# A mixture-of-experts stage: experts of at most 64 rows multiply whole fp32 weights in two half-width stationary tiles

## The chip, the cores and the metric

The kernel runs on one NeuronCore of a Trainium2 chip. The metric is device time in microseconds, the median of 3 runs.

## The reference

Two layers of a streaming encoder trunk on 256 tokens of width 1024, all in fp32. Layer 0 ends with a dense SwiGLU, layer 1 with a top-2-of-8 expert SwiGLU (width 3584 an expert). The change lies in the latter alone:

```
logits = (xf @ w_router) + b_router
top_logit, top_idx = lax.top_k(logits, TOP_K)
top_w = softmax(top_logit)
# for each expert e, on the tokens that chose it:
out = (silu(xb @ w1[e]) * (xb @ w3[e])) @ w2[e]
# y[token] += out * weight
```

Each expert's weights are 44 MB (w1 and w3 1024x3584, w2 3584x1024), read once however many tokens chose it. The counts of rows are found at run time.

## The kernel before, in words

**Pieces.** All weights stream from HBM through a ring `w_raw` of RING = 6 slots of 1 MiB (128 partitions x 2048 fp32), loaded by SyncE (line 390, `stream` lines 392 to 402). The load of piece i waits until `piece_used` says that piece i - 6 is no longer needed. An expert has 42 pieces: for each of its NP = 7 panels of 512 columns two of kind A (w1), two of B (w3) and two of C (w2); the order is A A B B and then, for panels 1 to 6, A A B B C C with the C of the panel before, and C C at the end (lines 117 to 126). An A or B piece is 4 k-blocks x 512 columns, a C piece 2 k-blocks x 1024.

**The split.** To multiply in one pass each, ScalarE (ACT) rounds a piece to `w_hi` (`round_at`, line 755) and VectorE (DVE) takes the rest, `w_lo = w_raw - w_hi` (`rest_at`, line 1300), both in SPLIT = 3 buffers; DVE's step raises `piece_used`, which frees the raw slot. TensorE (PE) multiplies hi x hi, hi x lo and lo x hi (`product`, lines 1426 to 1428), and raises `split_used` behind each piece.

**An expert on PE** (`expert`, line 1902). The rows of one block (at most 128 tokens, stationary) are multiplied by pieces 0 and 1 (A) and 2 and 3 (B) of panel 0 into banks HW1 and HW3 (`up`, line 1928). Between pieces 1 and 2 the previous expert's result is scattered to the tokens (`scatter_rows`, line 1884). Then a loop of six panels (line 1995): pieces 4, 5 (A), 6 (B), `turn` of the previous panel's gate, 7 (B), 8, 9 (C, `down`, line 1946). Then the last turn, the gather of the next expert's rows (line 2001), and pieces 10 and 11, the last down products. Piece numbers in a loop are those of its first panel, with an offset.

**Kinds of experts**, by count: over 192 rows two blocks; 129 to 192 packed (the second block of 64 rows holds hi in its lower and lo in its upper half); 65 to 128 one block; at most 64 `few`. On PE the last two share the code `expert(1)`. It tests `count > HALF_P` in `down` (line 1950): over 64 rows, lo x hi products are added; for at most 64, `gT_hi` holds gT's high part in columns 0 to 63 and its rest in 64 to 127, and both go as one stationary operand (`packed_product`). The two halves meet in the scatter, through a `place` copied into both halves of the partitions (lines 785 to 789). ACT and DVE have a body of their own for `few` (lines 748 and 1294), with lines 1325 to 1328 writing the rest of gT.

**The end of an expert.** ACT's `tail` (line 834) rounds pieces 12, 13 and 14, which are pieces 0, 1 and 2 of the next expert, while PE makes the last down products, then copies half of the result out of PSUM (line 845). DVE's (line 1376) makes w_lo of 12 and 13, copies the other half (line 1385), then makes w_lo of 14.

**Kept busy.** `stay_busy` (line 1464) multiplies constants where PE has nothing to do.

The attention stage, unchanged, has fp32 products with 64 stationary columns (lines 1540 and 1541), for head h into partitions 0 to 63 or 64 to 127 of bank 7:

```
par, pair = h % 2, h // 2
rows = slice(par * HD, (par + 1) * HD)
MM(ps[rows, 7, pair * SEQ:(pair + 1) * SEQ], proj[:, 0, v], w0, start=True, stop=False)
ins = MM(ps[rows, 7, pair * SEQ + P:(pair + 1) * SEQ], proj[:, 1, v], w1, start=False, stop=True)
```

## Time and profile before

| what | value |
|---|---|
| median of 3 runs | 1780.33 us (1778.4 to 1780.91) |
| span of the profiled execution | 1779.2 us |
| instructions | 21351 |
| DMA over the span | 502.24 MB, mean 282 GB/s |
| w_raw loads of the experts | 336 of 1024 KB |

The profile is of one execution. The span runs from its first to its last instruction; its own time is this span with what little lies around it, and the median of the runs is 1.1 us above it. Busy times of PE are modelled and overlap the next instruction's, so distances between starts say more than lengths. DMA share is the mean busy share of the 16 DMA engines; it can exceed 1 a little, as packets overlap.

### The profile page before, as it was taken

The numbers are of one execution on the slowest core, as the hardware profiler recorded it, in microseconds if no ns is written. First come the engines' busy times: TensorE is split into PE (matmuls) and PEld (weight loads), VectorE is DVE, ScalarE is ACT, GpSimd is POOL, SyncE is SP. The second block draws the span as 40 slices with busy tenths as digits, with TensorE's granted clock in tenths as the row PEclk, the third lists the DMA queues.
The fourth block names the chain that finished last, engine by engine and source line by source line (L and its number), as shares of the span: only waits on it lengthen the run. The fifth ranks groups of instructions, "written<-read, shape, count | busy, mean of one in ns | idle before, by whom it ended". The sixth has DMA issues, their size and how long they took to land.

```text
span 1779.2 us, 21351 instructions
## 1 busy us (share of the span) xinstructions
PE 1695.2 (95%) x7542; PEld 1306.9 (73%) x7543; DVE 1375.4 (77%) x1171; ACT 1026.8 (58%) x823; POOL 36.7 (2%) x40
## 2 busy tenths in 40 slices
PE   5999899999999898999999999999899999999995
PEld 2587758887677766777877778887677777787773
DVE  5686868676786886888888966656488889888887
ACT  1375433433465335777767765454477777777772
POOL 1100010000100000000000000000000000000000
PEclk9999999999999998999999999999999999999998
DMA  9885459774685246999999976666499999999992
GB/s 358 306 319 180 154 180 333 279 260 142 245 295 172 97 175 243 384 377 339 369 329 342 386 285 214 212 213 234 138 371 394 335 378 385 336 370 359 341 379 84
DMA packets 210530, 502.24 MB, mean 282 GB/s; under 512 B 9137, under 2 KB 13409, under 8 KB 210481
## 3 DMA queue, kind: packets, MB, share of 16 engines
q1 hardware_dynamic: 208770, 496.15, 77.5%
q0 software_dynamic: 1712, 5.43, 1.0%
q8 instruction: 32, 0.52, 0.1%
q14 instruction: 16, 0.13, 0.0%
HBM read 500.50 MB, written 1.05 MB: 282 GB/s over the span
## 4 chain that ended last, share of the span: by engine, by line
PE 84%; DVE 9%; issue 4%; DMA 2%; ACT 1%; DVEq 0%; SPq 0%; ACTq 0%
PE ps L1426 20%; PE ps L1428 19%; PE ps L1427 19%; PE ps L1432 5%; PE ps L1433 5%; PE ps L1437 4%; DVE w_lo L1300 3%; PE ps L1880 2%; PE ps L1953 2%; PE ps L1871 2%; PE ps L1925 2%; DMA w_raw<-in_w_mod_mix_dram 1%; DVE gates L1095 1%; DMA w_raw<-in_w_in_dram 1%; PE ps L1488 1%
## 5 line engine op out<-in xcount | busy, mean ns | idle before, releaser
L1300 DVE TENSOR_TENSOR w_lo<-w_raw,w_hi 128x2048 fp32r<-128x2048 f32 x333 | 757.9, 2290 | 197.3 <-ACT w_hi L755 195.4
L755 ACT CAST w_hi<-w_raw 128x2048 fp32r<-128x2048 f32 x333 | 635.9, 1910 | 199.7 <-PE ps L1433 107.3
L1426 PE MATMUL ps<-w_hi,actT_hi 128*128 128x512 f32 (+1 forms) x1464 | 584.2, 399 | 31.7 <-issue 11.2
L1428 PE MATMUL ps<-w_hi,actT_lo 128*128 128x512 f32 (+1 forms) x1464 | 567.3, 387 | 0.0
L1427 PE MATMUL ps<-w_lo,actT_hi 128*128 128x512 f32 (+1 forms) x1464 | 566.8, 387 | 0.0
L1426 PEld LDWEIGHTS ps<-w_hi,actT_hi 128*128 128x128 f32 x1464 | 277.0, 189 | 103.4 <-issue 26.6
L1428 PEld LDWEIGHTS ps<-w_hi,actT_lo 128*128 128x128 f32 x1464 | 276.9, 189 | 57.6
L1427 PEld LDWEIGHTS ps<-w_lo,actT_hi 128*128 128x128 f32 x1464 | 277.5, 190 | 55.2 <-issue 3.3
L878 DVE TENSOR_TENSOR w_lo<-w_raw,w_hi 128x2048 fp32r<-128x2048 f32 x81 | 185.4, 2290 | 91.3 <-ACT w_hi L498 91.0
L498 ACT CAST w_hi<-w_raw 128x2048 fp32r<-128x2048 f32 x81 | 154.5, 1909 | 112.0 <-PE ps L1428 98.8
L1432 PE MATMUL ps<-w_hi,gT_hi 128*128 128x512 f32 x448 | 183.3, 409 | 4.7 <-issue 1.9
L1433 PE MATMUL ps<-w_lo,gT_hi 128*128 128x512 f32 x448 | 177.1, 395 | 0.0
L905 DVE SCALAR_TENSOR_TENSOR mod_acc<-w_raw,c_act,mod_acc 128x512 f32<-128x512 f32 x176 | 120.1, 747 | 10.5 <-DMA w_raw<-in_w_mod_mix_dram 10.5
L1432 PEld LDWEIGHTS ps<-w_hi,gT_hi 128*128 128x128 f32 x448 | 84.1, 188 | 43.7 <-issue 26.3
L1433 PEld LDWEIGHTS ps<-w_lo,gT_hi 128*128 128x128 f32 x448 | 84.2, 188 | 17.6
L1437 PE MATMUL ps<-w_raw,actT_raw 128*128 128x512 f32 x144 | 66.4, 617 | 4.8 <-DMA w_raw<-in_w_in_dram 4.0
L1437 PEld LDWEIGHTS ps<-w_raw,actT_raw 128*128 128x128 f32 x144 | 27.9, 197 | 39.5 <-issue 37.4
L1426 PE MATMUL ps<-w_hi,gT_hi 128*128 128x512 f32 x136 | 54.1, 398 | 2.2 <-DVE gT_hi L1327 2.2
L765 ACT ACTIVATE silu<-ps 128x512 f32<-128x512 f32 x56 | 33.5, 599 | 39.2 <-PE ps L1428 38.9
L1427 PE MATMUL ps<-w_lo,gT_hi 128*128 128x512 f32 x136 | 54.1, 398 | 0.0
L1428 PE MATMUL ps<-w_hi,gT_lo 128*128 128x512 f32 x136 | 53.5, 393 | 0.0
L779 ACT ACTIVATE gT_hi<-ps 128x256 fp32r<-128x256 f32 (+1 forms) x63 | 27.9, 453 | 37.0 <-PE ps L1925 37.0
(249 smaller groups left out, 1283.9 us busy)
## 6 DMA issues: line engine op xcount, KB each, us to landing
w_raw<-in_exp_w_dram SPq DMA_DIRECT2D x336, 1024.0 KB, 5.9
w_raw<-in_ffn_w_dram SPq DMA_DIRECT2D x33, 1024.0 KB, 5.3
w_raw<-in_w_mod_mix_dram SPq DMA_DIRECT2D x24, 1024.0 KB, 9.2
w_raw<-in_w_mod_ffn_dram SPq DMA_DIRECT2D x24, 1024.0 KB, 5.7
w_raw<-in_w_gate_dram SPq DMA_DIRECT2D x24, 1024.0 KB, 6.8
w_raw<-in_w_in_dram SPq DMA_DIRECT2D x14, 1024.0 KB, 6.4
w_raw<-in_w_out_dram SPq DMA_DIRECT2D x8, 1024.0 KB, 5.1
w_raw<-in_w_branch_c_dram SPq DMA_DIRECT2D x4, 1024.0 KB, 5.0
```

Of the source, the lines that this page charges most:

```text
L498: nc.scalar.copy(w_hi[:, j % SPLIT, :], w_raw[:, i % RING, :]).then_inc(split_hi, 1)
L755: nc.scalar.copy(w_hi[:, i % SPLIT, :], w_raw[:, i % RING, :]).then_inc(split_hi, 1)
L878: TTn(w_lo[:, j % SPLIT, :], w_raw[:, i % RING, :], w_hi[:, j % SPLIT, :].bitcast(F32), ALU.subtract).then_inc(piece_used, 1)
L905: ins = STT(acc, w[:, k, n * BANK:(n + 1) * BANK], c_act[:, 2 * (q % 4) + k:2 * (q % 4) + k + 1], acc, ALU.mult, ALU.add)
L1300: TTn(w_lo[:, i % SPLIT, :], w_raw[:, i % RING, :], w_hi[:, i % SPLIT, :].bitcast(F32), ALU.subtract).then_inc(piece_used, 1)
L1426: MM(to, hi, w_h, start=first, stop=False)
L1427: MM(to, hi, w_l, start=False, stop=False)
L1428: return MM(to, lo, w_h, start=False, stop=last)
L1432: MM(to, packed, w_h, start=first, stop=False)
L1433: return MM(to, packed, w_l, start=False, stop=last)
L1437: return MM(to, actT_raw[:, k, t * P:(t + 1) * P], w_raw[:, slot, at * width:(at + 1) * width], start=first, stop=last)
L1871: ins = MM(to, part[:, t, k * P:(k + 1) * P], pick[:, t, b * P:(b + 1) * P], start=t == 0, stop=t == 1)
```

## The change

Experts of at most 64 rows get a body of their own, `few_expert`, on all three engines.
- DVE adds the two parts of the gathered rows to `x_few`, fp32, 64 columns for each of 8 k-blocks.
- PE multiplies pieces 0 to 2, which are split already, in both parts as fp32 (`up_split`), and all others straight from `w_raw` as fp32 (`up_raw`, `down_raw`), as soon as they have landed. Each product of 512 columns is cut in two of 256, or two banks' worth are put in the halves of one bank: one stationary tile of 64 columns writes PSUM partitions 0 to 63, the other 64 to 127.
- silu and gate work on 128 partitions x 256 columns; two transposes a panel take the place of four.
- DVE passes `split_used` on to `piece_used` (`met`) instead of making w_lo. ACT rounds nothing in the panels.
- At the end, pieces 12 to 14 (0 to 2 of the next expert) are rounded and subtracted after the last down product and the copy-out.
- `down` of the other kinds loses the test on the count.

The diff, cut to its core (ACT, DVE and PE in this order):

```diff
@@ -280,6 +281,9 @@
+
+        x_few = silu[:, 1, :].rearrange("p (k q) -> p k q", k=KD)
+        gT_few = gated[:, 1, 0:HALF_N].rearrange("p (c q) -> p c q", c=4)
...
@@ -853,6 +856,51 @@
+def few_expert():
+    loads0, done0 = act.snap(e * EXPERT.landed[0]), act.snap(e * EXPERT.n_split + moe_splits)
+    panel_0 = act.snap(e * NP + moe_panels)
+    def gate_of(a_last, done, panel):
+        act.wait_ge(split_used, done + (a_last + 1 + SPLIT))
+        act.wait_ge(gated_ready, panel)
+        A(silu[:, 0, 0:HALF_N], ps[:, HW1, 0:HALF_N], ACT.Silu).then_inc(silu_ready, 1)
+    def gT_part(turned):
+        act.wait_ge(gT_sent, turned)
+        A(gT_few.rearrange("p (h c) q -> p h c q", h=2),
+          ps[:, HW1, 0:HALF_N].rearrange("p (c h q) -> p h c q", c=2, h=2), ACT.Copy).then_inc(gT_hi_ready, 1)
+    act.sem_inc(xg_hi_ready[1], 1)
+    act.sem_inc(fold_copied, FOLDS)
+    act.sem_inc(place_copied, 1)
+    act.wait_ge(split_hi, done0 + (SPLIT - RAW_PIECES))
+    act.sem_inc(split_hi, EXPERT.n_split - SPLIT)
+    gate_of(1, done0, panel_0)
+    act.wait_ge(place_sent, e + 1)
+    A(place[:, 0, :], ps[:, 0, 0:SEQ], ACT.Copy).then_inc(place_ready, 1)
+    with act.Fori(1, NP) as p:
+        done, at = act.snap(done0 + (p - 1) * PANEL_PIECES), act.snap(panel_0 + p)
+        gate_of(5, done, at)
+        gT_part(at)
+    gT_part(panel_0 + NP)
+    loads6, done6 = act.snap(loads0 + (NP - 2) * 16), act.snap(done0 + (NP - 2) * PANEL_PIECES)
+    def rows_out():
+        act.wait_ge(split_used, done0 + (EXPERT.n_split + SPLIT))
+        A(hbuf[0:HALF_P, 0, BANK:D], ps[HALF_P:P, 0, :], ACT.Copy).then_inc(y_act, 1)
+    with act.If(e < EXPERTS - 1):
+        gathered_rows(0, e + 2, 6)
+        rows_out()
+        for i in (12, 13, 14):
+            round_at(i, loads6, done6)
+    with act.Else():
+        rows_out()
...
@@ -1394,6 +1441,55 @@
+def few_expert():
+    done0, panel_0 = dve.snap(e * EXPERT.n_split + moe_splits), dve.snap(e * NP + moe_panels)
+    def met(i, done):
+        dve.wait_ge(split_used, done + (i + 1 + SPLIT))
+        dve.sem_inc(piece_used, 1)
+    def gate_of(b_last, done, panel):
+        met(b_last, done)
+        dve.wait_ge(silu_ready, panel + 1)
+        TTn(gated[:, 0, 0:HALF_N], silu[:, 0, 0:HALF_N], ps[:, HW3, 0:HALF_N], ALU.mult).then_inc(gated_ready, 1)
+    dve.sem_inc(xg_lo_ready[1], 1)
+    dve.sem_inc(fold_added, FOLDS)
+    dve.sem_inc(gT_lo_ready, NP)
+    dve.wait_ge(xg_hi_ready[0], e + 1)
+    dve.wait_ge(xg_lo_ready[0], e + 1)
+    TTn(x_few, actT_hi[:, :, 0:HALF_P].bitcast(F32), actT_lo[:, :, 0:HALF_P].bitcast(F32), ALU.add).then_inc(packed_ready, 1)
+    with dve.If(e > 0):
+        add_rows(e)
+    nc.vector.memset(hbuf[HALF_P:P, 0, :], 0.0)
+    gate_of(3, done0, panel_0)
+    pick_tokens(e + 1)
+    with dve.Fori(1, NP) as p:
+        done, at = dve.snap(done0 + (p - 1) * PANEL_PIECES), dve.snap(panel_0 + p)
+        for i in (4, 5, 6):
+            met(i, done)
+        gate_of(7, done, at)
+        for i in (8, 9):
+            met(i, done)
+    done6 = dve.snap(done0 + (NP - 2) * PANEL_PIECES)
+    def rows_out():
+        for i in (10, 11):
+            met(i, done6)
+        nc.vector.tensor_copy(hbuf[0:HALF_P, 0, 0:BANK], ps[0:HALF_P, 0, :]).then_inc(y_dve, 1)
+    with dve.If(e < EXPERTS - 1):
+        gathered_rows(0, e + 2, 2)
+        rows_out()
+        for i in (12, 13, 14):
+            rest_at(i, done6)
+    with dve.Else():
+        rows_out()
...
@@ -1946,16 +2043,11 @@
         pe.wait_ge(piece_used, done + (i + 1 + RING))
-        if blocks == 1:
-            with pe.If(count > HALF_P):
-                for c in range(2):
-                    for n in range(2):
-                        MM(bank(n), gT_lo[:, 0, 2 * h + c, :], split_piece(i, c, n * BANK, D)[0], start=False, stop=False)
         for b in range(blocks):
             for c in range(2):
                 k = 2 * h + c
                 for n in range(2):
-                    ins = (packed_product if blocks == 1 else multiply(b))(bank(2 * b + n), gT_hi[:, b, k, :], gT_lo[:, b, k, :], *split_piece(i, c, n * BANK, D),
+                    ins = multiply(b)(bank(2 * b + n), gT_hi[:, b, k, :], gT_lo[:, b, k, :], *split_piece(i, c, n * BANK, D),
                                       False, closes and k == 3)
         ins.then_inc(split_used, 1)
 
@@ -2005,6 +2097,94 @@
+def few_expert():
+    loads0, done0 = pe.snap(e * EXPERT.landed[0]), pe.snap(e * EXPERT.n_split + (MOD0.n_used + LAYER_PIECES + MIX.n_used))
+    panel_0 = pe.snap(e * NP + len(DENSE_PANELS))
+    def half(to, h, n=BANK):
+        return ps[h * HALF_P:(h + 1) * HALF_P, to, 0:n]
+    def up_split(i, kind, h):
+        pe.wait_ge(piece_used, done0 + (i + 1 + RING))
+        to = {"A": HW1, "B": HW3}[kind]
+        for k in range(4 * h, 4 * h + 4):
+            for w_part in (w_hi, w_lo):
+                for c in range(2):
+                    at = k % 4 * BANK + c * HALF_N
+                    ins = MM(half(to, c, HALF_N), x_few[:, k, :], w_part[:, i % SPLIT, at:at + HALF_N].bitcast(F32),
+                             start=k == 0 and w_part is w_hi, stop=k == KD - 1 and w_part is w_lo)
+        ins.then_inc(split_used, 1)
+    def landed(i, loads):
+        pe.wait_ge(raw_loaded[i % RING], loads + (moe_loads[i % RING] + (i // RING + 1) * 16))
+    def up_raw(i, kind, h, loads):
+        landed(i, loads)
+        to = {"A": HW1, "B": HW3}[kind]
+        for k in range(4 * h, 4 * h + 4):
+            for c in range(2):
+                at = k % 4 * BANK + c * HALF_N
+                ins = MM(half(to, c, HALF_N), x_few[:, k, :], w_raw[:, i % RING, at:at + HALF_N],
+                         start=k == 0, stop=k == KD - 1)
+        ins.then_inc(split_used, 1)
+    def down_raw(i, h, loads, closes=False):
+        landed(i, loads)
+        for c in range(2):
+            for n in range(2):
+                at = c * D + n * BANK
+                ins = MM(half(0, n), gT_few[:, 2 * h + c, :], w_raw[:, i % RING, at:at + BANK],
+                         start=False, stop=closes and c == 1)
+        ins.then_inc(split_used, 1)
+    def turn(gates):
+        pe.wait_ge(gated_ready, gates)
+        for c in range(2):
+            ins = TR(ps[:, HW1, c * P:(c + 1) * P], gated[:, 0, c * P:(c + 1) * P], ident)
+        ins.then_inc(gT_sent, 1)
+    pe.wait_ge(packed_ready, e + 1)
+    up_split(0, "A", 0)
+    up_split(1, "A", 1)
+    with pe.If(e > 0):
+        scatter_rows(e)
+    up_split(2, "B", 0)
+    pe.wait_ge(added, e * 4 + 4)
+    for t in range(TT):
+        ins = TR(ps[:, 0, t * P:(t + 1) * P], pick_w[:, t, 0:P], ident)
+    ins.then_inc(place_sent, 1)
+    up_raw(3, "B", 1, loads0)
+    pe.wait_ge(place_ready, e + 1)
+    MM(bank(0), zeros[:, 0:P], zeros[:, :], start=True, stop=False)
+    with pe.Fori(1, NP) as p:
+        loads, at = pe.snap(loads0 + (p - 1) * 16), pe.snap(panel_0 + p)
+        pe.wait_ge(silu_ready, at)
+        up_raw(4, "A", 0, loads)
+        up_raw(5, "A", 1, loads)
+        pe.wait_ge(gated_ready, at)
+        up_raw(6, "B", 0, loads)
+        pe.wait_ge(silu_ready, at + 1)
+        turn(at)
+        up_raw(7, "B", 1, loads)
+        pe.wait_ge(gT_hi_ready, at)
+        down_raw(8, 0, loads)
+        down_raw(9, 1, loads)
+    turn(panel_0 + NP)
+    with pe.If(e < EXPERTS - 1):
+        pe.wait_ge(pick_ready, e + 2)
+        gather(0, e + 2, 6, 2)
+    with pe.Else():
+        stay_busy(3, 6)
+    pe.wait_ge(gT_hi_ready, panel_0 + NP)
+    loads6 = pe.snap(loads0 + (NP - 2) * 16)
+    down_raw(10, 0, loads6)
+    down_raw(11, 1, loads6, closes=True)
```

## Rows read from the trace of the kernel before

**Rows 1.** The page: busy time and instructions of each engine.
```profile
PE 1695.2 (95%) x7542; PEld 1306.9 (73%) x7543; DVE 1375.4 (77%) x1171; ACT 1026.8 (58%) x823; POOL 36.7 (2%) x40
```

**Rows 2.** Source line 1327, the small row of the experts of at most 64 rows.
```profile
L1327 DVE TENSOR_TENSOR gT_hi<-ps,gT_hi x42: 415/418/422, 699.0 to 1751.8; 128x256 fp32r<-128x256 f32 x42
```

**Rows 3.** Windows, one an expert: busy PE, PEld, DVE, ACT, POOL, clock, DMA share, GB/s.
```profile
674.00:793.50 119.50, 116.66 (x512) 91.75 (x513) 98.72 (x59) 87.69 (x60) 0.00 (x0) 0.97 0.92 338
793.50:921.40 127.90, 127.90 (x577) 102.45 (x577) 109.66 (x67) 91.70 (x62) 0.00 (x0) 1.00 0.99 357
921.40:1041.40 120.00, 117.06 (x521) 91.17 (x521) 105.53 (x66) 90.11 (x62) 0.00 (x0) 1.00 0.97 355
1041.40:1254.00 212.60, 209.00 (x945) 168.99 (x944) 128.32 (x96) 106.15 (x91) 0.00 (x0) 1.00 0.64 215
1264.00:1389.00 125.00, 122.04 (x528) 93.84 (x529) 101.38 (x63) 86.48 (x59) 0.00 (x0) 0.99 0.89 326
1389.00:1509.00 120.00, 117.05 (x521) 91.08 (x520) 106.13 (x66) 90.38 (x63) 0.00 (x0) 1.00 0.99 364
1509.00:1637.00 128.00, 128.00 (x578) 102.49 (x577) 109.76 (x67) 91.69 (x62) 1.04 (x2) 1.00 0.99 356
1637.00:1757.00 120.00, 116.44 (x495) 88.39 (x493) 102.28 (x65) 85.98 (x60) 0.00 (x0) 1.00 0.85 315
```

**Rows 4.** Windows of shorter stretches; the last lies in the sixth expert's panel loop.
```profile
14.00:41.00 27.00, 20.88 (x60) 10.12 (x58) 17.05 (x25) 2.23 (x4) 0.00 (x0) 1.00 1.03 409
674.00:680.00 6.00, 6.00 (x14) 4.74 (x15) 0.00 (x0) 1.76 (x2) 0.00 (x0) 0.50 0.01 3
1264.00:1267.10 3.10, 3.06 (x7) 2.48 (x8) 0.00 (x0) 0.00 (x0) 0.00 (x0) 0.50 0.00 0
1420.00:1500.00 80.00, 77.26 (x335) 60.05 (x336) 71.66 (x45) 60.12 (x40) 0.00 (x0) 1.00 1.03 382
```

**Rows 5.** DMA issues, 1420 to 1500 us.
```profile
w_raw<-in_exp_w_dram SPq DMA_DIRECT2D x30, 1024.0 KB, 7.6
```

**Rows 6.** DMA issues, 1272 to 1283 us, where each load is alone.
```profile
w_raw<-in_exp_w_dram SPq DMA_DIRECT2D x2, 1024.0 KB, 5.0
```

**Rows 7.** Timeline of PE, the transposes of two panels of the first expert.
```profile
713.09 0.60 PE L1925 MATMUL ps<-cst,gated 128*128 128x128 f32 x4
...
729.39 0.60 PE L1925 MATMUL ps<-cst,gated 128*128 128x128 f32 x4
```

**Rows 8.** Waits in the sixth expert's panel loop, 1420 to 1500 us.
```profile
PEld ps L1426 <- DVE w_lo L1300: 4.2, 5, 0.9
```

**Rows 9.** Timeline of PE around the end of the fifth expert.
```profile
1383.44 1.95 PE L1871 MATMUL ps<-pick,h_lo 128*128 128x128 f32 x16
...
1394.51 3.60 PE L1880 MATMUL ps<-hbuf,place 128*128 128x512 f32 x8
```

**Rows 10.** Timeline of PE, 522 to 524 us: start, length, then the instructions merged.
```profile
522.24 0.66 PE L1540 MATMUL ps<-z_sb,proj 128*64 128x256 f32 x4
522.73 0.40 PE L1541 MATMUL ps<-z_sb,proj 128*64 128x128 f32 x4
522.94 0.65 PE L1540 MATMUL ps<-z_sb,proj 128*64 128x256 f32 x4
523.38 0.44 PE L1541 MATMUL ps<-z_sb,proj 128*64 128x128 f32 x4
```

**Rows 11.** Timeline of ACT, then DVE, around the end of the fifth expert.
```profile
1387.36 3.78 ACT L755 CAST w_hi<-w_raw 128x2048 fp32r<-128x2048 f32 x2 [2.35 <-PE ps L1433]
...
1391.03 0.60 ACT L845 ACTIVATE hbuf<-ps 128x512 f32<-128x512 f32 x1
...
1391.51 0.68 DVE L1385 COPY hbuf<-ps 128x512 f32<-128x512 f32 x1
...
1392.11 2.28 DVE L1300 TENSOR_TENSOR w_lo<-w_raw,w_hi 128x2048 fp32r<-128x2048 f32 x1
```

**Rows 12.** Timeline of DVE at the end of the seventh expert.
```profile
1639.11 2.28 DVE L1300 TENSOR_TENSOR w_lo<-w_raw,w_hi 128x2048 fp32r<-128x2048 f32 x1
```

More of the change, by code:

```diff
@@ L183 @@
 HALF_P = P // 2
+HALF_N = BANK // 2
 FOLDS = 2 * len(EXPERT_PANELS)
@@ L777, in gT_part @@
                                 for b in range(blocks):
-                                    n = HALF_P if few or b and packed else P
+                                    n = HALF_P if b and packed else P
                                     ins = A(gT_hi[:, b, :, 0:n], ps[:, HW1 + 2 * b, :].rearrange("p (c q) -> p c q", q=P)[:, :, 0:n], ACT.Copy)
@@ L864, in _ @@
                             with act.Else():
-                                expert(1, few=True)
+                                few_expert()
                     for t in range(TT):
@@ L1405, in _ @@
                             with dve.Else():
-                                expert(1, few=True)
+                                few_expert()
                     add_rows(EXPERTS)
@@ L2019, in _ @@
                             pe.sem_inc(gathered_lo[1], 1)
-                            expert(1)
+                            with pe.If(count > HALF_P):
+                                expert(1)
+                            with pe.Else():
+                                few_expert()
                         nc.regs_mov(rows_reg, count)
```

35 lines of the change are left out of this document (17 added, 18 removed).

## The prediction

> **What bounds the kernel now.** I read the page first: TensorE (PE) is busy 95% of the span [rows 1], which invites the thought that fewer or cheaper products must pay. But the share is an average, so I looked next for the part that the change touches. Line 1327 ran 42 times, 7 panels each [rows 2]; it also serves the one packed expert (7 of them), so five experts have at most 64 rows. The windows by expert place them: the first, third, fifth, sixth and eighth. The fourth is packed, the second and seventh have 65 to 128 rows. The edges are the first product of an expert and its last down product [rows 3]. Few experts cost 119.5 to 125.0 us each, about 604 us together.
>
> The third thing to see is at the end of the rows: in the third and sixth expert DMA moves 355 and 364 GB/s at a share of 0.97 and 0.99, while PE works too [rows 3]. In the panel loop alone it is 382 GB/s at a share of 1.03 [rows 4], and a load takes 7.6 us from issue to landing [rows 5] against 5.0 us when it is alone [rows 6]: loads queue there. 1.049 MB at 382 GB/s is 2.745 us a piece, 16.5 us for the six of a panel. PE turns over a panel in 16.3 us [rows 7]. So two limits lie within 1% of each other. The waits show only the first: PE's weight loads lose 0.8 us a panel to w_lo [rows 8], and no wait for a landing. **A faster PE meets the DMA at once; the loop can give back nearly nothing.** What is left is the 4.7 us by which 120 us exceeds 42 pieces x 2.745 = 115.3 us, and it lies at the seams between experts.
>
> **PE in the new loop.** Each fp32 product is two instructions in the trace: one of 512 columns costs 0.43 us (8 in 3.60, less the 0.17 of the last one's tail) [rows 9], so one of 256 costs 0.215. Do the two half-width tiles overlap? This kernel shows it: line 1540 and line 1541 multiply fp32 with 64 stationary columns into the lower and upper half of one bank, eight instructions of 256 columns and eight of 128. One after another they need 8 x 0.215 + 8 x 0.108 = 2.58 us; they ran from 522.24 to 523.82, 1.3 us of it before the last one's tail [rows 10]. They overlap fully. A raw up piece is 4 k x 2 tiles x 2 = 16 instructions of 256 columns, two at a time: 1.72 us. A raw down piece, 8 of 512 columns: 1.72 us. A split up piece (0 to 2), both parts: 32, 3.44 us. A panel is 6 x 1.72 + two transposes 0.3 + two changes of tile shape 0.2 = 10.8 us, against 16.3 now. The 16.5 us of its loads then set the pace: +0.1 us a panel at worst, 0 taken, since the measured 2.745 is in the sums below anyhow.
>
> The Trainium skill (TensorE: Matmul & The Clock Gate, Part 3) gives 2.38 times for three column tiles, 0.79 of full overlap. By that, as an estimate, a panel would be 13.7 us, still hidden, and the split pieces at a seam 2.7 us longer, 14 us over five experts. Lines 1540 and 1541 show full overlap [rows 10], so the sum doesn't use it.
>
> **What ACT and DVE give up** in the loop (the roundings, the subtractions, gT_lo) is hidden behind the DMA and worth 0. The new DVE step that only passes split_used on to piece_used makes a slot free after PE rather than after DVE: in the loop this is 1.9 us after landing, with five more loads queued (13 us), so it costs 0. SP issues the same 336 loads. Silu and gate at 256 columns are shorter and off the path.
>
> **The seams.** Here the change moves work. Before, w_lo of the next expert's pieces 0 and 1 is made ahead of the end, and PE goes on without a pause. Now ACT first waits for the last down product, copies out (0.60), and only then rounds piece 0 (1.9, half of 3.78); DVE then makes three w_lo at 2.23 each (6.7) [rows 11]. Call the end of the last down product 0.
> - Few to few (the sixth expert): 0.2 + 0.6 + 1.9 + 6.7 + the sum x_few 0.7 (128x512, by the 0.68 of the copy-out [rows 11]) + 0.4 for semaphores = 10.5 us until PE starts, where it was 0.
> - Then, until slot 3 is free: three split pieces 10.3, scatter 3.4 [rows 9], turned places 0.3, raw piece 3 1.7, changes of shape and signals 0.8: 16.5 us.
> - Where the stage and the fifth expert start after a pause, the granted clock was 0.50 for the first 6.0 and 3.1 us of work [rows 4]: 3.0 and 1.5 us lost. I take 2.2 for the new pauses.
> - Slot 3 comes free at 29.2. All six slots were full by then (slots 0 to 2 reload by about 20), so DMA stands idle. Load 9 lands 5.0 us later [rows 6], at 34.2. Pieces 10 to 39 follow at the DMA's pace: 30 x 2.745 = 82.4. From the landing of 39: down 1.9, transposes 0.3, gather 3.7 (two of 1.95 less the tails) [rows 9], two down pieces 3.4: 9.3. Sum 125.9 against 120.0 [rows 3]: **+5.9**.
> - After a 65-to-128 expert (third, eighth): its w_lo are made early; the last ends at 1641.39 [rows 12], 4.4 us after the end, x_few to 5.3. 5.3 + 16.5 + 2.2 + 5.0 + 82.4 + 9.3 = 120.7 against 120.0: +0.7; the eighth has three filler products (2.6) in place of the gather, as before, so its load-bound end is 1.1 shorter: -0.4.
> - After the packed one (fifth): PE starts at 1264, as before. 16.5 + 3.4 for the second block's scatter + 1.5 of clock + 5.0 + 82.4 + 9.3 = 118.1 against 125.0: **-6.9**.
> - The first: 16.5 - 3.4 (no scatter) + 3.0 + 5.0 + 82.4 + 9.3 = 112.8 against 119.5: **-6.7**.
> - The second and seventh are paced by PE (busy 127.9 of 127.9). They now start when w_lo of piece 0 is done, 0.2 + 0.6 + 1.9 + 2.2 + 0.3 = 5.2 us late, plus 2.0 of clock, less 1.0 for the branch on the count taken out of 14 down steps (no row prices it; between 0 and 2.0): +6.2 each, **+12.4**.
> - The fourth (packed) waits on ACT for its second block of rows; two more roundings, 3.8 [rows 11], now stand before that copy, and 2.0 of clock: **+5.8**.
>
> Sum: 5.9 + 0.7 - 0.4 - 6.9 - 6.7 + 12.4 + 5.8 = +10.8 us. The profiled execution spans 1779.2 us, 1.1 under the median of 1780.33; on the median the forecast is 1791.1. No row shows the clock after a 10 us pause; its bounds are 0 and 3.0 us at each of the six new pauses (-13 to +5). The cost of a piece is bounded by 2.56 us (the 409 GB/s of the opening stage [rows 4]) and 2.77 us (the 379 GB/s that a slightly poorer 80 us would give): -27 to +4.
>
> **Rivals.**
> 1. The clock stays up at the seams, because the pauses end sooner than I sum them: all 13 us of clock return, and 1778 is left, 1775 if each pause is also half a microsecond shorter. For: the 1.00 of most experts' windows [rows 3]. Against: the fifth's half clock follows a pause of some 6 us (10.0 less the gather), shorter than 10.5 [rows 3, 4]. Chance 0.16.
> 2. Loads go faster once ACT and DVE no longer read and write every piece: at the 409 GB/s of the opening stage, 30 x 0.18 x 5 = 27 us less, 1764. Against: the share was 1.03 in both stretches [rows 4], so 382 is what busy DMA engines give for these pieces. Chance 0.10. The Trainium skill (DMA: Bandwidth & Descriptors, Bandwidth) puts 16 MB at 425 GB/s; by that figure it would be an estimated 1750; no stretch here reaches it.
> 3. Entering other code costs PE time: few experts now have a body of their own. Between the packed expert's end and the fifth's start lie 10.0 us [rows 3], only 3.7 of them the gather. If up to 4 us of such a delay adds at each of the four new changes of body, instead of hiding in the pauses of 5 us that are there anyway, +16: 1807. Chance 0.15.
> 4. In the loop the tiles don't overlap, or PE, busy 0.66 of the time, is granted half its clock. A panel is then 64 x 0.215 + 16 x 0.43 + 0.4 = 21.1 us, over the 16.5 of the loads; six panels 28 more, split and last pieces some 15 more, five times: +215 and up, near 2010. It decides from 16.5 us of PE a panel. Against: the overlap seen [rows 10], and the clock of 1.00 from 14 to 41 us with PE busy 20.88 of 27 us between loads [rows 4]. Chance 0.07.
> 5. The change doesn't act (no such experts): line 1327's count speaks against it [rows 2]; 1780, chance 0.02.
>
> **How the numbers follow.** The forecast, 1784 to 1803, has 0.48, and 0.02 is left for nothing named. A measurement here can tell about 0.2% (3.6 us) from no change. Faster: all of 2, two thirds of 1 and a little of the forecast's spread, 0.24. Same: the rest of 1, rival 5 and the low edge of the forecast, 0.14. Slower: 0.62. The range, 1764 to 1811, takes in the bounds of clock and loads and rivals 1 to 3; it leaves out 4 and half of the tails, under 2 in 10.
>
> **What would show it.** Right: in the loop PE waits for landings, about 1 us a piece, and periods stay at 16.2 to 16.6 us at a clock of 1.00; at a few expert's end PE stands 5 to 11 us, then a clock of 0.50; DMA idles some 11 us before load 9; the first and fifth experts become shorter, the second, fourth, sixth and seventh longer. Wrong: a panel period under 16.0 (rival 2) or over 17 (rival 4), no half clock at the seams (rival 1), or PE pauses above 11 us with w_lo long done (rival 3).

## The result, and the profile after

The changed kernel takes 1793.72 us (median of 4 runs, 1791.77 to 1794.21) against 1779.7 for the kernel before beside it: a ratio of 1.0074, 95% interval 1.006 to 1.0089. It is slower by 14.0 us as the medians stand, by 13.2 as the ratio has it. The profiled execution spans 1792.2 us, which is 13.0 over the span of before, and this is the difference that the traces can account for.

The page of the changed kernel: the span, PE's busy row, and the raw products of the few experts with PE's idle time ahead of them. They answer to [rows 1].

```profile
span 1792.2 us, 22136 instructions
...
PE 1595.7 (89%) x8267; PEld 1098.1 (61%) x8268; DVE 929.4 (52%) x951; ACT 645.0 (36%) x618; POOL 36.7 (2%) x40
...
L2130 PE MATMUL ps<-w_raw,silu 128*64 128x256 f32 x2000 | 238.8, 384 | 54.0 <-DMA w_raw<-in_exp_w_dram 53.9
...
L2140 PE MATMUL ps<-w_raw,gated 128*64 128x512 f32 x560 | 133.1, 601 | 29.4 <-DMA w_raw<-in_exp_w_dram 29.4
```

PE works 100 us less than before, and waits 53.9 + 29.4 us for landings of w_raw. That is the story of the loop: the work is gone, and a wait stands where most of it was.

The windows, one an expert, in the columns of [rows 3], each from the last down product before it (or the first product of its own after a longer break) to its own last one:

```profile
678.70:789.00 110.30, 93.91 (x657) 48.05 (x657) 5.35 (x12) 8.06 (x17) 0.00 (x0) 0.97 0.88 333
789.00:922.70 133.70, 128.89 (x578) 103.55 (x576) 112.17 (x68) 95.02 (x63) 0.00 (x0) 0.99 1.02 369
922.70:1042.50 119.80, 97.55 (x666) 49.29 (x665) 14.05 (x21) 10.46 (x19) 0.00 (x0) 0.97 0.86 325
1042.50:1262.30 219.80, 212.80 (x946) 172.12 (x945) 130.62 (x97) 109.45 (x92) 0.00 (x0) 0.98 0.67 224
1275.00:1391.70 116.70, 99.90 (x673) 50.31 (x673) 9.01 (x17) 8.06 (x17) 0.00 (x0) 0.99 0.84 314
1391.70:1517.30 125.60, 97.83 (x667) 49.32 (x665) 17.17 (x22) 14.14 (x21) 0.00 (x0) 0.95 0.94 354
1517.30:1651.90 134.60, 129.79 (x578) 104.25 (x576) 112.13 (x68) 95.02 (x63) 1.05 (x2) 0.97 1.01 364
1651.90:1769.40 117.50, 95.51 (x640) 46.13 (x639) 12.88 (x20) 9.43 (x18) 0.00 (x0) 0.99 0.86 322
```

Against the lengths in [rows 3]: first -9.2, second +5.8, third -0.2, fourth +7.2, fifth -8.3, sixth +5.6, seventh +6.6, eighth -2.5. The stage's first product comes at 678.7 and not 674.0 (+4.7), the stretch from the fourth to the fifth is 12.7 us and not 10.0 (+2.7), and what follows the eighth is 0.6 longer: +13.0. (Of this 0.6, some 0.5 comes from rounded edges: the last down product ends 22.5 us before the span's end in the kernel before and 22.6 here.)

Two shorter windows, the first products of the sixth expert and 64 us of its panel loop, to be held against [rows 4]:

```profile
1402.50:1408.10 5.60, 5.59 (x26) 3.22 (x28) 0.00 (x0) 0.00 (x0) 0.00 (x0) 0.50 1.06 388
1440.00:1504.00 64.00, 48.28 (x334) 22.06 (x332) 1.68 (x4) 3.06 (x8) 0.00 (x0) 1.00 1.04 394
```

In the loop DMA moves 394 GB/s at a share of 1.04, and the clock is 1.00. The loads of the stretch of [rows 5] now take 13.7 us to land, since some five are on their way at a time:

```profile
w_raw<-in_exp_w_dram SPq DMA_DIRECT2D x33, 1024.0 KB, 13.7
```

In these views `x_few` goes by the name of the buffer that it lies in, `silu`. PE around the starts of experts (timeline; in brackets the idle time ahead, and what ended it): the first, the second, the fourth, the fifth, then three rows of the seam between the fifth and the sixth, which answer to [rows 9]:

```profile
678.72 1.12 PE L2116 MATMUL ps<-w_hi,silu 128*64 128x256 f32 x4 [14.50 <-issue]
...
793.89 0.79 PE L1522 MATMUL ps<-w_hi,actT_hi 128*128 128x512 f32 x1 [4.81 <-DVE w_lo L1345]
...
1051.13 0.79 PE L1522 MATMUL ps<-w_hi,actT_hi 128*128 128x512 f32 x1 [4.79 <-ACT actT_hi L745]
...
1275.00 1.12 PE L2116 MATMUL ps<-w_hi,silu 128*64 128x256 f32 x4 [9.00 <-issue]
...
1388.19 3.65 PE L2140 MATMUL ps<-w_raw,gated 128*64 128x512 f32 x16
1402.51 1.12 PE L2116 MATMUL ps<-w_hi,silu 128*64 128x256 f32 x4 [10.67 <-DVE silu L1464]
...
1412.31 3.70 PE L1976 MATMUL ps<-hbuf,place 128*128 128x512 f32 x8
```

And what ACT and DVE do at that seam, against [rows 11]:

```profile
1391.89 0.59 ACT L894 ACTIVATE hbuf<-ps 64x512 f32<-64x512 f32 x1 [4.36 <-PE ps L2140]
1392.38 3.69 ACT L756 CAST w_hi<-w_raw 128x2048 fp32r<-128x2048 f32 x2
1397.07 1.90 ACT L756 CAST w_hi<-w_raw 128x2048 fp32r<-128x2048 f32 x1 [1.00 <-DMA w_raw<-in_exp_w_dram]
...
1392.00 0.68 DVE L1483 COPY hbuf<-ps 64x512 f32<-64x512 f32 x1 [2.48 <-PE ps L2140]
1394.30 4.50 DVE L1345 TENSOR_TENSOR w_lo<-w_raw,w_hi 128x2048 fp32r<-128x2048 f32 x2 [1.62 <-ACT w_hi L756]
1399.00 2.29 DVE L1345 TENSOR_TENSOR w_lo<-w_raw,w_hi 128x2048 fp32r<-128x2048 f32 x1 [0.20 <-ACT w_hi L756]
1401.67 0.69 DVE L1464 TENSOR_TENSOR silu<-actT_hi,actT_lo 128x512 f32<-128x512 f32 x1 [0.38 <-issue]
```

The last down product ends at 1391.8. ACT copies out (0.59) and rounds pieces 0, 1 (3.69) and, after 1.00 us of waiting for its landing, piece 2; DVE makes three w_lo and then x_few, 1401.67 to 1402.36; PE starts at 1402.51, 10.67 us after it stopped, and at a clock of 0.50 for the first 5.6 us.

Here x_few ends the pause. At the stage's start and before the fifth expert it doesn't. DVE there, to be held against PE's starts at 678.72 and 1275.00:

```profile
672.59 0.69 DVE L1464 TENSOR_TENSOR silu<-actT_hi,actT_lo 128x512 f32<-128x512 f32 x1 [6.74 <-issue]
...
1268.96 0.69 DVE L1464 TENSOR_TENSOR silu<-actT_hi,actT_lo 128x512 f32<-128x512 f32 x1
```

The last input of the first product is there 5.4 us before it starts, both times. In the kernel before the gathered rows were there 3.6 us (fifth) and 4.4 us (first) ahead.

### The profile page after: what moved, and what is told of

Its sections match the earlier page's. It is cut to its first block, busy times and chain, and to the rows that moved or that the text cites. A ratio compares the mean times of both kernels' runs of the same rounds, so it can differ in the third digit from the quotient of the medians.

```text
span 1792.2 us, 22136 instructions
## 1 busy us (share of the span) xinstructions
PE 1595.7 (89%) x8267; PEld 1098.1 (61%) x8268; DVE 929.4 (52%) x951; ACT 645.0 (36%) x618; POOL 36.7 (2%) x40
## 4 chain that ended last, share of the span: by engine, by line
PE 68%; DMA 20%; DVE 6%; issue 3%; ACT 2%; SPq 1%; DVEq 0%; ACTq 0%
DMA w_raw<-in_exp_w_dram 19%; PE ps L1522 14%; PE ps L1524 13%; PE ps L1523 13%; PE ps L2140 4%; PE ps L1533 4%; PE ps L2116 4%; PE ps L2130 3%; PE ps L1528 2%; PE ps L1529 2%; PE ps L1976 2%; DMA w_raw<-in_w_mod_mix_dram 1%; PE ps L1967 1%; ACT w_hi L756 1%; DVE w_lo L926 1%
## 5 line engine op out<-in xcount | busy, mean ns | idle before, releaser
L1522 PE MATMUL ps<-w_hi,actT_hi 128*128 128x512 f32 (+1 forms) x904 | 359.2, 397 | 23.3 <-DVE w_lo L1345 9.6
L1345 DVE TENSOR_TENSOR w_lo<-w_raw,w_hi 128x2048 fp32r<-128x2048 f32 x138 | 315.5, 2291 | 119.9 <-ACT w_hi L756 117.9
L1524 PE MATMUL ps<-w_hi,actT_lo 128*128 128x512 f32 (+1 forms) x904 | 349.7, 387 | 0.0
L1523 PE MATMUL ps<-w_lo,actT_hi 128*128 128x512 f32 (+1 forms) x904 | 349.5, 387 | 0.0
L756 ACT CAST w_hi<-w_raw 128x2048 fp32r<-128x2048 f32 x138 | 262.6, 1908 | 112.5 <-PE ps L1529 62.9
L2130 PE MATMUL ps<-w_raw,silu 128*64 128x256 f32 x2000 | 238.8, 384 | 54.0 <-DMA w_raw<-in_exp_w_dram 53.9
L926 DVE TENSOR_TENSOR w_lo<-w_raw,w_hi 128x2048 fp32r<-128x2048 f32 x81 | 185.3, 2289 | 91.7 <-ACT w_hi L502 91.5
L2130 PEld LDWEIGHTS ps<-w_raw,silu 128*64 128x64 f32 x2000 | 134.8, 136 | 158.1 <-DMA w_raw<-in_exp_w_dram 95.0
L502 ACT CAST w_hi<-w_raw 128x2048 fp32r<-128x2048 f32 x81 | 154.5, 1908 | 113.0 <-PE ps L1524 98.9
L2140 PE MATMUL ps<-w_raw,gated 128*64 128x512 f32 x560 | 133.1, 601 | 29.4 <-DMA w_raw<-in_exp_w_dram 29.4
L1522 PE MATMUL ps<-w_hi,gT_hi 128*128 128x512 f32 x248 | 99.9, 403 | 2.2 <-DVE gT_hi L1374 2.2
L1523 PE MATMUL ps<-w_lo,gT_hi 128*128 128x512 f32 x248 | 98.8, 398 | 0.0
```

The source lines that it names most:

```text
L502: nc.scalar.copy(w_hi[:, j % SPLIT, :], w_raw[:, i % RING, :]).then_inc(split_hi, 1)
L756: nc.scalar.copy(w_hi[:, i % SPLIT, :], w_raw[:, i % RING, :]).then_inc(split_hi, 1)
L926: TTn(w_lo[:, j % SPLIT, :], w_raw[:, i % RING, :], w_hi[:, j % SPLIT, :].bitcast(F32), ALU.subtract).then_inc(piece_used, 1)
L1345: TTn(w_lo[:, i % SPLIT, :], w_raw[:, i % RING, :], w_hi[:, i % SPLIT, :].bitcast(F32), ALU.subtract).then_inc(piece_used, 1)
L1522: MM(to, hi, w_h, start=first, stop=False)
L1523: MM(to, hi, w_l, start=False, stop=False)
```

## The experiments

Differences are told against the changed kernel's 1793.7. Lengths of experts in experiments run from one ACT copy-out of the last down products to the next. Behind the second and the seventh expert this copy comes some 1.8 us after the product, since a rounding stands before it, so this scale differs by as much from the windows above. On it the changed kernel's second to eighth experts take 135.5, 118.0, 219.9, 129.4, 125.5, 136.4 and 115.7 us.

**Is the seam on the path?** In the few expert's tail on ACT:

```diff
 rows_out()
+for n in range(2):
+    nc.scalar.copy(w_hi[:, 0, :], w_hi[:, 1, :].bitcast(F32)).then_inc(spare_a, 1)
+    act.wait_ge(spare_a, e * 2 + (n + 1))
 for i in (12, 13, 14):
     round_at(i, loads6, done6)
```

> The changed kernel, with two more copies of 128x2048 on ACT (1.9 us each) between a few expert's copy-out and its rounding of the next expert's piece 0. Theory (the seam lies on the path one for one): 3.8 us at each of the four ends of a few expert that has a successor, +15 us, near 1809; the PE pauses of 10.7 and 4.8 us become 14.5 and 8.6. Rival (the seam is slack, because the loads set the end of an expert anyway): within 3 us of 1793.7.

Measured 1809.57 us, ratio 1.0163 (1.0148 to 1.0179): +15.9, where 15 was expected. PE at the sixth expert's start:

```profile
1415.79 1.12 PE L2121 MATMUL ps<-w_hi,silu 128*64 128x256 f32 x4 [13.92 <-DVE silu L1469]
```

The pause grew by 3.3 us here (the 1.00 us for the landing of piece 2 took up part of the 3.8), and from 4.8 to 8.8 before the second and fourth expert. A microsecond put into the seam costs a microsecond. Whether one taken out comes back this run can't say; the kernels with unsplit pieces below can.

**Do the two tiles work at the same time?**

```diff
-for c in range(2):
-    at = k % 4 * BANK + c * HALF_N
-    ins = MM(half(to, c, HALF_N), x_few[:, k, :], w_raw[:, i % RING, at:at + HALF_N], ...)
+at = k % 4 * BANK
+ins = MM(half(to, 0), x_few[:, k, :], w_raw[:, i % RING, at:at + BANK], ...)
...
-ins = MM(half(0, n), gT_few[:, 2 * h + c, :], ...)
+ins = MM(half(n, 0), gT_few[:, 2 * h + c, :], ...)
```

with silu, gate and transposes to match.

> The changed kernel, with the unsplit fp32 products in one stationary tile of 64 columns over all 512 columns of the weights (lower rows of PSUM only), instead of two tiles of 256 columns side by side. Theory (the two tiles run at the same time, and without that PE is the bound): a panel takes 6 x 3.44 + 0.5 = 21 us of PE against 16.0 of loads, 5 x 6 x 5 = 150 us, and the split and last pieces some 15 us in each of five experts: near 2015. Rival (the loads hide this too, or one tile runs twice as fast for it): below 1830.

Measured 2073.18 us, ratio 1.1644 (1.1623 to 1.1666). The rival falls. PE in a panel of the first expert, one tile, then the window over it:

```profile
740.42 7.03 PE L2137 MATMUL ps<-w_raw,gated 128*64 128x512 f32 x16
747.28 10.46 PE L2127 MATMUL ps<-w_raw,silu 128*64 128x512 f32 x24
757.68 0.66 PE L2145 MATMUL ps<-cst,gated 128*128 128x128 f32 x4
758.26 3.65 PE L2127 MATMUL ps<-w_raw,silu 128*64 128x512 f32 x8
```

```profile
740.00:800.00 60.00, 60.00 (x146) 19.29 (x144) 2.04 (x3) 2.54 (x5) 0.00 (x0) 1.00 0.88 293
```

PE is busy 60.00 of 60 us. 24 instructions of 512 columns (three pieces) take 10.46 us, 0.436 each, and 16 of them 7.03. One piece is 8 of them, 3.5 us. In the changed kernel one piece in two tiles is the next row: 16 instructions of 256 columns, 8 + 8 side by side, in 1.95 us, of which 0.22 is the last one's tail; one after another they would need 3.4.

```profile
750.45 1.95 PE L2130 MATMUL ps<-w_raw,silu 128*64 128x256 f32 x16 [0.77 <-DMA w_raw<-in_exp_w_dram]
```

Two tiles overlap fully, as [rows 10] had it. The Trainium skill (TensorE: Matmul & The Clock Gate, Part 3) measures 2.38 times for three column tiles of 32; no run here has three, and for two of 64 the factor is 2.0. My sum for this kernel, 2015, was 58 us short: I had compared six panels of 21 us with six of 16. But a few expert of the changed kernel comes to its loop with slots full and passes it in 89 us (125.6 less 10.7 of pause, 2.8 of clock, 15.8 of first pieces and scatter, and 7.4 of gather and last pieces), so 40 us are lost there and not 30.

**Why are the loads faster than in my sum?** I had read 2.745 us a piece off the loop of before. First, the work of ACT and DVE put back without its waits (ACT copies w_hi to w_hi, DVE subtracts w_lo from w_lo, six each a panel; code as in the first experiment, with a semaphore of its own):

> The changed kernel, with the six roundings and six subtractions of a panel put back as bare SBUF work: ACT copies w_hi to w_hi and DVE subtracts w_lo from w_lo, 128x2048 each, nothing in the panel loop waits for them but ACT and DVE themselves. Theory (the loads got faster, 2.745 to 2.66 us a piece, because ACT and DVE no longer read and write every piece): the piece goes back to 2.74, 30 x 0.08 x 5 = +12 us, near 1806. Rival (the steadier release of the slots, or the raw buffer's reads, made the loads faster): piece stays at 2.66, within 3 us of 1793.7.

Measured 1827.73 us, ratio 1.0254 (1.0226 to 1.0281), 34 us slower and not 12. Between the landings of loads 9 and 39 the five few experts lose 13.8 us, much as the theory has it, but 24 us more are lost behind load 39, where gate and gather now wait for copies and subtractions. This kernel also gives every slot back behind a subtraction, and its clock falls in three of the five loops. So each part by itself. ACT's copies alone:

> The changed kernel, with ACT's six copies of 128x2048 a panel put back as bare SBUF work, DVE left as it is, so that slots are given back at once and issue to landing should stay near 13.7 us. Theory 1 (the work of ACT and DVE on SBUF slows the loads): landings show gaps of 3 us and more again, the panel of loads goes from 15.97 towards 16.3 us, 0.2 to 0.3 x 30 = 6 to 9 us, near 1801. Theory 2 (the 2.745 us of the kernel before was the pace at which its slots came free, and the loads can always do 2.66): the panel stays at 15.97, within 3 us of 1793.7.

Measured 1801.77 us, ratio 1.0121 (1.0105 to 1.0137). And the late release alone:

```diff
-for i in (4, 5, 6):
-    met(i, done)
-gate_of(7, done, at)
+for i in (4, 5, 6):
+    met(i, done, 2)
+gate_of(7, done, at, 2)
```

`gate_of` also gives slot 7 back behind its product here and no longer before it, and this product now comes after piece 8.

> The changed kernel, with the slots of pieces 4 to 7 of each panel of a few expert given back one or two pieces later than they are free (no work added, nothing else waits). Theory (the loads got faster because slots come free at once after landing and up to five loads queue, so no DMA engine runs dry): issue to landing falls from 13.7 to about 8 us, and the mean piece goes from 2.66 back to 2.70 or more, 30 x 0.04 x 5 = +6 us or more, near 1800. Rival (the work of ACT and DVE on every piece slowed the loads): piece stays 2.66, within 3 us of 1793.7.

Measured 1810.9 us, ratio 1.0169 (1.0154 to 1.0184). Windows in the panel loops (last two columns: DMA share and GB/s), first both kinds of work, then ACT's alone in the fifth and the sixth expert, then the late release:

```profile
1460.00:1520.00 60.00, 48.53 (x336) 23.96 (x334) 52.00 (x27) 48.24 (x32) 0.00 (x0) 0.94 1.03 384
```

```profile
1310.00:1374.00 64.00, 50.07 (x348) 23.85 (x350) 1.69 (x4) 54.27 (x37) 0.00 (x0) 1.00 1.04 393
1440.00:1504.00 64.00, 53.34 (x352) 25.83 (x350) 1.69 (x4) 50.42 (x34) 0.00 (x0) 0.90 1.03 385
```

```profile
1455.00:1519.00 64.00, 48.13 (x328) 22.02 (x329) 1.68 (x4) 3.07 (x8) 0.00 (x0) 1.00 1.04 394
```

Neither ACT's copies by themselves nor the late release lower the steady rate. It is 394 or 395 GB/s in all five loops of the late kernel, and 393 or 394 in three of five with ACT's copies; in the third and the sixth, where the clock fell to 0.92 and 0.90, it is 387 and 385 (in the eighth the clock fell to 0.92 as well, at 394). Both kinds of work together run at 380 to 384 in the last four loops, at a clock of 0.94 in two of them and 1.00 in the other two. But these are means. Here are the last 18 loads of the third expert's loop with both kinds of work, then two windows of the kernel before, in the first expert's loop and the third's:

```profile
996.00:1043.00 47.00, 35.96 (x248) 16.18 (x244) 40.91 (x21) 34.52 (x24) 0.00 (x0) 1.00 1.04 395
```

```profile
732.00:764.00 32.00, 30.92 (x135) 23.79 (x134) 28.16 (x16) 23.82 (x17) 0.00 (x0) 1.00 1.04 393
940.00:1020.00 80.00, 77.25 (x335) 59.62 (x334) 71.17 (x40) 60.74 (x40) 0.00 (x0) 1.00 1.02 377
```

With DVE busy 41 of 47 us and ACT 35, it is 395; with DVE busy 28 of 32 us in the kernel before, 393. So the work of ACT and DVE together doesn't lower the steady rate either: the first theory falls. What lowers the means are single loads that land 0.4 to 1.2 us late, more of them early in a loop; what delays these stays open. And in the few experts' loops of the kernel before PE turned over a panel in 16.3 us and neither it nor ACT or DVE waited for a landing, so that over many panels its loads could average no more than 6.29 MB in 16.3 us, 386 GB/s. The 382 of [rows 4] is near that. It was PE's pace and some late loads, and no ceiling of the DMA engines.

The two kernels with one change each lost their time elsewhere. The late one (17 us, where 6 or nothing was expected) loses it while the queue fills again: from the landing of load 9 to that of load 39 it takes 84.3 us for 80.6, nearly all of it in the first six loads (20.3 us for 16.7), at the same 394 GB/s once it runs. The one with ACT's copies hits theory 1's 1801 by luck, for most of its loads keep their pace. It loses its time to the clock: silu and gT wait behind three copies, PE stands 2.7 to 2.9 us in most panels, and after some of these pauses the granted clock was 0.50 (in the third, sixth and eighth expert; in the first and fifth three such pauses each left it at 1.00):

```profile
1436.47 6.62 PE L2156 MATMUL ps<-w_raw,gated 128*64 128x512 f32 x16 [2.94 <-ACT gated L875]
```

That is 6.62 us for two down pieces that take 3.65 at full clock. The sixth expert, with a mean clock of 0.90 in its loop, is 2.1 us longer, the third 3.6.

**What does the half clock cost?** Products that nobody reads, in the pauses:

```diff
+stay_busy(4, 6)
+pe.wait_ge(piece_used, done0 + (1 + RING))
+stay_busy(2, 6)
 pe.wait_ge(packed_ready, e + 1)
 up_split(0, "A", 0)
```

and four before the first product of an expert with 65 to 128 rows.

> The changed kernel, with products that nobody reads in the PE pauses: four of 512 columns as a few expert's first work, two more behind the arrival of its first split piece, four before the first product of an expert of 65 to 128 rows. Theory (half clock after each pause costs 1.6 to 2.8 us): the half-clock spells go from the seams and 8 to 11 us return, 1783 to 1786. Rival (the clock is no loss, since loads or w_lo set the pace there): within 3 us of 1793.7. Beside it, for the 14.5 us pause at the stage's start and the 9.0 us before the fifth expert: if entering the body costs the time, the first of these products also starts only 5 us or more after the gather's end; if a wait costs it, they start at once.

Measured 1801.32 us, ratio 1.0117 (1.0101 to 1.0132): 7.6 slower, which neither had. Where the pause was 5 us it worked: the second, third, seventh and eighth expert have no spell at 0.50 at their start and are 1.4, 1.9, 2.4 and 1.3 us shorter. Elsewhere it showed what I hadn't seen. Timeline of PE at the stage's start and at the sixth expert's:

```profile
679.37 8.22 PE L1563 MATMUL ps<-cst 128*128 128x512 f32 x12 [12.62 <-issue]
...
1411.09 7.59 PE L1563 MATMUL ps<-cst 128*128 128x512 f32 x12 [8.92 <-issue]
```

The first four of these products wait for nothing but the expert's gathered rows, and at the sixth's start these were copied 2 us before PE stopped. Yet the products start 8.92 us after that (12.62 at the stage's start), at a clock of 0.50, behind the pause and not in it, and push the real work back. So it isn't w_lo alone that PE stands for. The packets of the instruction queue (count, MB, share) in the changed kernel's pause at that seam:

```profile
q8 instruction: 3, 0.05, 1.9%
```

There are none there in the kernel before. So the body of few experts is entered late, most likely because its instructions are fetched; the other orders of the bodies, below, bear this out. At this seam w_lo and x_few, ending at 1402.36, hide it. Before the third and the eighth expert the pause holds no such packet, and x_few ends it after 5.5 us: coming from the body for 65 to 128 rows, the entry costs nothing that shows.

**Does the place of the body matter?** The few body first on PE behind the loop's head:

> The changed kernel, with the few expert's body written first on PE, right behind the head of the loop over experts, instead of last. Theory (PE waits for instructions when it jumps to a far body): the pause at the stage's start falls from 14.5 towards the 5.7 us it had before and the one before the fifth expert from 9.0 towards 6.3, 5 to 11 us less, 1783 to 1789, unless the other bodies' entries pay it back. Rival (each first visit or change of body costs the same wherever it lies): within 3 us of 1793.7.

Measured 1798.4 us, ratio 1.0108 (1.0093 to 1.0124): 4.7 slower. PE at the starts of the first and second expert:

```profile
673.71 1.12 PE L2116 MATMUL ps<-w_hi,silu 128*64 128x256 f32 x4 [9.27 <-DVE silu L1464]
...
796.98 0.79 PE L1522 MATMUL ps<-w_hi,actT_hi 128*128 128x512 f32 x1 [12.58 <-issue]
```

The stage starts 5.0 us earlier, as expected, and the second expert's body, now far, costs 7.8 us more, with three packets of the instruction queue in its pause:

```profile
q8 instruction: 3, 0.05, 2.4%
```

The fifth is 2.6 us longer and the sixth, without a fetch, 2.0 shorter. The pause before the fifth, which was to fall towards 6.3 us, grew from 9.00 to 10.00, with three packets in it:

```profile
1280.00 1.12 PE L2116 MATMUL ps<-w_hi,silu 128*64 128x256 f32 x4 [10.00 <-issue]
```

Where the body lies does matter, against the rival. But the theory was right only at the stage's start; what was gained there was paid back at two other entries.

Next, the size: without the body for over 192 rows, which no expert here enters (that body alone is left out).

> The changed kernel without PE's body for experts of more than 192 rows, which these inputs never enter (left out of the program, 320 of 3012 groups of PE instructions). Theory (the entry into the few body waits for instructions that no longer lie near enough): the few body lies nearer to the loop's head, the pause at the stage's start falls by 4 us or more and fetches between the fifth and sixth expert vanish: 1785 to 1790. Rival (an entry costs the same at any distance and size): within 3 us of 1793.7.

Measured 1790.91 us, ratio 1.0063 (1.0049 to 1.0077), 2.8 less, with overlapping intervals. The stage still starts at 678.3, and the pause before the sixth expert is 11.7 us with three fetches in it. That is the rival's side of the expectation: a tenth less code changes nothing that can be told. What decides whether a body is fetched (order, distance, or what ran before) stays open; only the orders below were tried.

**What is the seam worth when its work goes?** Pieces 0 to 2 of the few experts unsplit as well, from the second expert on; ACT and DVE read the next count and leave out its rounding:

```diff
-up_split(0, "A", 0)
-up_split(1, "A", 1)
-with pe.If(e > 0):
-    scatter_rows(e)
-up_split(2, "B", 0)
+with pe.If(e > 0):
+    up_raw(0, "A", 0, loads0)
+    up_raw(1, "A", 1, loads0)
+    scatter_rows(e)
+    up_raw(2, "B", 0, loads0)
+with pe.Else():
+    up_split(0, "A", 0)
+    up_split(1, "A", 1)
+    up_split(2, "B", 0)
```

> The changed kernel, with pieces 0 to 2 of a few expert also multiplied unsplit, but for the first expert's; ACT and DVE read the next expert's count and leave its rounding out where it is a few expert. Theory 1 (the entry into the few body costs PE 9 us by itself, as the filler products showed): fifth -6, sixth -7, third and eighth -13 each, 1755. Theory 2 (the seam is w_lo and x_few only, and both go or shrink): the pause before the sixth falls to about 2 us, fifth and sixth -14 each, 1740. Rival (the loads set the end of a few expert): within 3 us of 1793.7.

Measured 1766.84 us, ratio 0.9911 (0.9884 to 0.9938): 27 us less, faster than both. Theory 1 had 1755 and theory 2 1740, so both missed. The sixth expert is 6.2 us shorter and the fifth 5.1, as theory 1 has it, but the third 6.9 and the eighth 6.2 where 13 was expected (from last down product to last down product; no rounding stands before the copy-out here). The missed point: a split piece gives its slot back when w_lo is made, an unsplit one only when PE is through. In the third expert load 8 lands 20.4 us after the end of the second, where it was 9.2, and load 9 at 23.2 instead of 29.9: the DMA engines stand idle ahead of load 8 now. With w_lo gone, the fetch is bare at the sixth expert's start:

```profile
1387.18 1.12 PE L2156 MATMUL ps<-w_raw,silu 128*64 128x256 f32 x4 [9.20 <-issue]
```

Then the same with the few body first:

> As the kernel with pieces 0 to 2 unsplit, and the few expert's body first on PE behind the head of the loop. Theory 1 (instruction fetches): the pause at the stage's start falls by 5, the one before the second expert grows by 8, and few to few has no fetch, so that the sixth gains its whole 14 us: 1748 against 1755 of the other order. Theory 2 (no fetch on the path): the same as the other order within 3 us.

Measured 1763.08 us, ratio 0.9901 (0.9878 to 0.9925). The expectation had 1748; 3.8 us under the previous kernel is less than the spread of either's runs (1757.88 to 1768.69, 1757.93 to 1767.29). The traces do tell them apart: the first expert ends 3.6 us earlier, the second is 6.6 longer, the sixth 7.3 shorter. As with split pieces, the entry moved. And with the bodies in the order few, 65 to 128, packed, over 192:

> As the kernel with pieces 0 to 2 unsplit, with the PE bodies in the order few, 65 to 128, packed, over 192. Theory (a body that lies right behind one that was just run is entered without a long fetch): few to few keeps the short pause of 3.8 us, the entry into the second expert falls from 11.1 to about 5, and the stage's start keeps its 9.8: 1757 to 1760. Rival (a first visit is paid wherever the body lies): 1763, as with the few body first.

Measured 1752.67 us, ratio 0.9844 (0.983 to 0.9857), 41 us under the changed kernel and 28 under the kernel before, and some 4 under what the theory had. The pause before the second expert is 5.64 us, as it said, and the one before the fifth, of which it said nothing, fell from 7.59 to 3.75. PE at the sixth expert's start, and the windows of the fifth and sixth expert:

```profile
1375.98 1.55 PE L2156 MATMUL ps<-w_raw,silu 128*64 128x256 f32 x6 [3.81 <-DVE silu L1485]
```

```profile
1259.30:1372.20 112.90, 96.02 (x625) 47.46 (x625) 9.01 (x17) 8.06 (x17) 0.00 (x0) 0.97 0.94 354
1372.20:1484.80 112.60, 92.27 (x617) 45.75 (x617) 10.38 (x19) 8.66 (x18) 0.00 (x0) 0.97 1.04 391
```

No fetch lies in this pause, and x_few ends it after 3.81 us. The sixth expert now takes 112.6 us at a DMA share of 1.04 and 391 GB/s; 42 pieces at the loop's 394 would take 111.8. The loads now run through the seam as they do in the loop.

Last, this order alone, with pieces 0 to 2 split as in the change:

> The changed kernel (pieces 0 to 2 split), only the order of PE's bodies as few, 65 to 128, packed, over 192. With unsplit pieces 0 to 2 this order was worth 14 us (1766.8 to 1752.7). Theory (at a few expert's end two waits run side by side, w_lo with x_few and the instruction fetch, and the later one rules): taking away the fetch alone gains only at the stage's start (4 to 5 us) and little elsewhere, since w_lo and x_few end as late as before; the pause before the sixth stays near 10 us: 1786 to 1790. Rival (the fetch adds to the other wait): the same 14 us, 1780.

Measured 1785.08 us, ratio 1.0023 (1.0012 to 1.0034), 8.6 less. At the sixth expert's start:

```profile
1396.99 1.12 PE L2116 MATMUL ps<-w_hi,silu 128*64 128x256 f32 x4 [9.90 <-DVE silu L1464]
```

The pause is still 9.90 us with no fetch in it. So fetch and w_lo run side by side there, as the theory has it; the time lies 1 us under its range and 5 over the rival's 1780. (The ten runs reach from 1780.5 to 1788.6, and the profiled one is the longest, so the rival rests on the pause more than on the median.) The stage starts 5.0 us earlier, and the pause before the fifth fell from 9.00 to 3.56 us, of which only 1.3 reached the fifth's end: load 9 lands 2.4 us earlier and its last 30 loads take 1.1 more. The order alone gives 8.6 us, the unsplit pieces alone 27, both together 41: 5.5 more than the sum. At the sixth expert's start each lays bare what the other takes away.

## Why the prediction was right, and which terms were off

The forecast was 1791.1 (1764 to 1811) with 0.62 for slower; measured 1793.7. By the steps:

- **The loop gives back nothing to PE: right.** PE is busy 12.1 us a panel of the loop (48.28 of 64), and waits for landings fill it to 15.97. Where the slots were full at the start of a loop, PE passed the first panel in 10.86 us, as summed (10.8). The tiles overlap, as summed from [rows 10] (by the factor of 0.79 the panel is 13.5 us and not 13.7; nothing hangs on it); the kernel with one tile shows what rival 4 would have been, 2073.
- **The seam between two few experts: right.** 10.5 us were forecast for the pause and 10.67 measured, of which 0.8 are a wait for the landing of piece 2 that no term had (the other kernels with split pieces and no such wait stand 9.9); 34.2 from the end to the landing of load 9, measured 35.1 (1391.84 to 1426.94); 9.3 from load 39 to the end, measured 9.46. In all 125.9 forecast, 125.6 measured. The run with two more copies shows that this is on the path. What I had not seen is that a second wait, the fetch, lay beside w_lo.
- **The pieces: mis-sized.** "30 x 2.745 = 82.4" measured 80.4 to 81.0, 2.68 to 2.70 a piece. The step that failed reads the 382 GB/s at a share of 1.03 [rows 4] as what busy DMA engines give. It was near PE's own pace of 16.3 us a panel, and the kernel before itself held 393 for 32 us. So the two limits weren't 1% apart but 2: 16.3 and 15.97. For this reason the few experts came out shorter than summed: first 110.3 for 112.8, third 119.8 for 120.7, fifth 116.7 for 118.1, sixth 125.6 for 125.9, eighth 117.5 for 119.6, together 7.2 us less. Rival 2 was right that loads go faster, at 394 and not 409 GB/s, worth about a quarter of its price; its reason, that ACT and DVE no longer work on every piece, was not it, for with both at work the loads ran at 395.
- **Entering other code: a term that was missing.** I had it as rival 3 and at nothing in the sum. The first product of the stage came 4.7 us later, the fourth-to-fifth stretch 2.7 longer, together +7.4. The filler products and the two other orders of the bodies show that PE doesn't stand there for data. So rival 3 acted at two entries, half of the 16 us that it gave for four; before the sixth expert w_lo hid it, and before the third and the eighth there was none. At the stage's start the pause grew by 8.8 us, and not 4.7, for the gather ahead of it ended 4.1 us earlier than before, at full clock: the two cancel in part, and no term had either.
- **Second, seventh and fourth expert: right**, the fourth by 1.4 us less so: +5.8, +6.6 and +7.2 for +6.2, +6.2 and +5.8. The pauses are 4.81 and 4.79 us where 5.2 was summed.
- **The clock: right.** At 0.50 for 3.1 to 5.8 us of work behind every pause, even one of 4.8; filling four of them returned 1.3 to 2.4 us each, where 2.0 to 2.2 was taken. Rival 1 is out.
- The rest: +0.6 behind the eighth expert, most of it rounded edges. The missed terms, -7.2, +7.4, +1.4 (second, fourth and seventh) and +0.6, add to the 2.2 us between +10.8 and +13.0. The forecast was so near by luck: two errors of some 7 us cancelled. The direction didn't hang on it; without either, the sum stays above zero.

## What to carry to other kernels

Where two engines stand within a few per cent of each other (here 16.3 and 15.97 us a panel), making one faster pays only at the seams: count there what runs ahead now, what will run behind, and whether the loads stay queued meanwhile. Work that is made cheap in the steady loop should also be made cheap in the pieces that bridge to the next loop, for those are what PE waits for; here that was worth 27 us, and 41 with the bodies in another order, the loop nothing. A mean rate at a high DMA share isn't yet the DMA's limit: look for a stretch where the queue is full, and ask what pace the consumer allows. A new body of code behind a branch can have a price of its own at its entries (here at two of five bare, at one hidden), and a pause may hide it: take the other wait away and it shows.
